# Low parts of v and y moved from VectorE to GpSimd, and the v statistics and the decay rate moved earlier

### What does this kernel compute?

```python
def rglru_sgu_mixer(h, w_in, conv_w, conv_b, w_r, b_r, w_i, b_i, lam, ln_g, ln_b, w_s, b_s, w_out):
    z = h @ w_in
    a_x, a_g, b_u, b_v = jnp.split(z, 4, axis=-1)
    a_x = causal_dwconv(a_x, conv_w, conv_b)
    y_a = rg_lru(a_x, w_r, b_r, w_i, b_i, lam) * jax.nn.gelu(a_g)
    y_b = spatial_gating(jax.nn.gelu(b_u), jax.nn.gelu(b_v), ln_g, ln_b, w_s, b_s)
    return jnp.concatenate([y_a, y_b], axis=-1) @ w_out
```

### Which lines change?

The low parts of y (eight tiles) and of the first two tiles of v are written by GpSimd, placed among its weight units, instead of VectorE. On VectorE the statistics of v come ahead of the decay operations, the decay rate is worked out ahead of the first norm's statistics, the low parts of v come ahead of the first recurrence, and each later recurrence comes one turn earlier. On ScalarE the root of v's variance comes ahead of the four roots of the decay, and one weight unit ahead of two tiles of y. TensorE waits for the two halves of v on two semaphores (`v_lo`, `v_lo_dve`); the hunk that declares the second is left out here.

```diff
--- before.py
+++ after.py
...
@@ -364,6 +364,16 @@
             for c in range(3, U_AG0):
                 split_lo(c)
 
+            def v_split_lo(n):
+                pool.wait_ge(v_hi, n + 1)
+                nc.gpsimd.tensor_tensor(mxl[:, n], vg[:, n], mxh[:, n], ALU.subtract).then_inc(v_lo, 1)
+
+            def y_split_lo(s):
+                y = Y_ORDER[s]
+                pool.wait_ge(y_hi, s + 1)
+                nc.gpsimd.tensor_tensor(yl[:, y], (rec if y < MT_A else vg)[:, y % MT_A], yh[:, y],
+                                        ALU.subtract).then_inc(y_lo, 1)
+
             pool.wait_ge(raw_in[U_SGU % RAW], 16 * (U_SGU // RAW + 1))
             pool.wait_ge(w_lo, U_AG0)
             nc.gpsimd.memset(raw[CHUNK:P, U_SGU % RAW].rearrange("p (g i) -> p g i", g=GROUPS)[:, :, 0:CHUNK],
@@ -371,9 +381,24 @@
 
             pool.wait_ge(sgu_masked, 1)
             split_lo(U_AG0)
-            for c in range(U_SGU, 3 * RAW):
+            v_split_lo(0)
+            v_split_lo(1)
+            split_lo(U_SGU)
+            split_lo(U_AG1)
+            split_lo(U_AG1 + 1)
+            y_split_lo(0)
+            y_split_lo(1)
+            split_lo(U_AG1 + 2)
+            y_split_lo(2)
+            y_split_lo(3)
+            assert U_OUT == 3 * RAW
+            y_split_lo(4)
+            for m in range(1, MT_A):
+                split_lo(U_OUT + m - 1)
+                y_split_lo(4 + m)
+            for c in range(U_OUT + MT_A - 1, 4 * RAW):
                 split_lo(c)
-            with pool.Fori(0, UNITS // RAW - 3) as turn:
+            with pool.Fori(1, UNITS // RAW - 3) as turn:
                 for c in range(3 * RAW, 4 * RAW):
                     split_lo(c, turn)
 
@@ -480,11 +505,11 @@
                 act.wait_ge(ix_done, m + 1)
                 nc.scalar.activation(expm[:, m], rec[:, m], ACT.Tanh, scale=lru_rate[:, m:m + 1]).then_inc(tanh_done, 1)
             split_hi(U_BU + 3)
+            act.wait_ge(ln_var_done, 1)
+            nc.scalar.activation(ln_rstd, ln_var, ACT.Sqrt).then_inc(ln_root, 1)
             for m in range(MT_A):
                 act.wait_ge(expm_done, m + 1)
                 nc.scalar.activation(expm[:, m], expm[:, m], ACT.Sqrt, scale=-1.0).then_inc(expm_root, 1)
-            act.wait_ge(ln_var_done, 1)
-            nc.scalar.activation(ln_rstd, ln_var, ACT.Sqrt).then_inc(ln_root, 1)
             split_hi(U_BU + 4)
             for n in range(4):
                 act.wait_ge(ln_affine, n + 1)
@@ -509,9 +534,11 @@
                 nc.scalar.activation(yh[:, Y_ORDER[s]], src[:, Y_ORDER[s] % MT_A], ACT.Copy).then_inc(y_hi, 1)
 
             split_hi(U_AG0 + 3)
-            for s in range(4):
-                split_y(s)
+            split_y(0)
+            split_y(1)
             split_hi(U_SGU + 3)
+            split_y(2)
+            split_y(3)
             gelu_gate(0)
             split_y(4)
             for m in range(1, MT_A):
@@ -735,7 +762,6 @@
             dve.wait_ge(par_in, 16)
             link(ts(lru_rate, lam, -1.0, None, ALU.mult))
             tt(ln_var, lam, lru_rate, ALU.max).then_inc(lam_abs, 1)
-            statistics(0)
 
             def decay_rate():
 
@@ -752,6 +778,9 @@
                 link(stt(lru_rate, ln_rstd, 2.0, lru_rate, ALU.mult, ALU.add))
                 ts(lru_rate, lru_rate, -8.0, None, ALU.mult).then_inc(rate_done, 1)
 
+            decay_rate()
+            statistics(0)
+
             def scaled_out(unit, dst):
 
                 index = unit if unit < U_GATES else unit - 1 if unit <= U_AG0 else unit - 2
@@ -782,22 +811,20 @@
             conv_lo(MT_A - 1)
             for m in range(MT_A):
                 scaled_out(U_BV + m, vg[:, m])
-            decay_rate()
             for m in range(MT_A):
 
                 dve.wait_ge(gate_sig, 2 * m + 2)
                 tt(axc[:, m], axc[:, m], expm[:, m], ALU.mult).then_inc(ix_done, 1)
-            for m in range(MT_A):
-
-                dve.wait_ge(tanh_done, m + 1)
-                link(tt(rec[:, m], decay[:, m], decay[:, m], ALU.mult))
-                stt(expm[:, m], rec[:, m], 1.0, expm[:, m], ALU.add, ALU.mult).then_inc(expm_done, 1)
-
             for n in range(4):
                 dve.wait_ge(tr_mm, n + 1)
                 link(nc.vector.bn_stats(bn6[:, n], bank[SIDE_BANKS[n]][:]))
                 link(nc.vector.bn_aggr(ln_mv[:, n], bn6[:, n]))
             ts(ln_var, ln_mv[:, :, 1], EPS, None, ALU.add).then_inc(ln_var_done, 1)
+            for m in range(MT_A):
+
+                dve.wait_ge(tanh_done, m + 1)
+                link(tt(rec[:, m], decay[:, m], decay[:, m], ALU.mult))
+                stt(expm[:, m], rec[:, m], 1.0, expm[:, m], ALU.add, ALU.mult).then_inc(expm_done, 1)
             dve.wait_ge(ln_root, 1)
             link(nc.vector.reciprocal(ln_rstd, ln_rstd))
             link(tt(ln_tmp, ln_rstd, ln_rstd, ALU.mult))
@@ -821,13 +848,11 @@
 
             def v_split_lo(n):
                 dve.wait_ge(v_hi, n + 1)
-                tt(mxl[:, n], vg[:, n], mxh[:, n], ALU.subtract).then_inc(v_lo, 1)
-
-            recurrence(0)
-            v_split_lo(0)
-            v_split_lo(1)
+                tt(mxl[:, n], vg[:, n], mxh[:, n], ALU.subtract).then_inc(v_lo_dve, 1)
+
             v_split_lo(2)
             v_split_lo(3)
+            recurrence(0)
             scaled_out(U_BU + 1, gu[:, 1])
             scaled_out(U_BU + 2, gu[:, 2])
 
@@ -835,11 +860,6 @@
 
                 dve.wait_ge(gelu_g, m + 1)
                 tt(rec[:, m], rec[:, m], axp[:, 0:T], ALU.mult).then_inc(y_prod, 1)
-
-            def y_split_lo(s):
-                src = rec if Y_ORDER[s] < MT_A else vg
-                dve.wait_ge(y_hi, s + 1)
-                tt(yl[:, Y_ORDER[s]], src[:, Y_ORDER[s] % MT_A], yh[:, Y_ORDER[s]], ALU.subtract).then_inc(y_lo, 1)
 
             for gp in range(GROUPS // 2):
                 for half in range(2):
@@ -866,17 +886,15 @@
                 if gp == 0:
                     scaled_out(U_BU + 3, gu[:, 3])
             scaled_out(U_AG0, axp[:, 0:T])
-            for s in range(4):
-                y_split_lo(s)
+            recurrence(1)
             gated_product(0)
             for m in range(1, MT_A):
 
                 dve.wait_ge(y_prod, 4 + m)
                 scaled_out(U_AG1 + m - 1, axp[:, 0:T])
-                recurrence(m)
-                y_split_lo(3 + m)
+                if m < MT_A - 1:
+                    recurrence(m + 1)
                 gated_product(m)
-            y_split_lo(3 + MT_A)
 
             def residual_tiles(first_unit, stage):
                 for m in range(KT):
@@ -1192,7 +1210,7 @@
                     pe.wait_ge(w_lo, U_AG1 + 1)
                     tiles(bank[MIX_BANKS[(U_AG1 - 2) % 4]][:], U_AG1, range(4), True, False, (xh, xl))
                 if item < 2:
-                    pe.wait_ge(v_lo, 2 * half + 2)
+                    pe.wait_ge(v_lo_dve if half else v_lo, 2)
                 if item < 4:
                     pe.wait_ge(ln_norm, item + 1)
                 else:
```

More of the change, by code:

```diff
@@ L225, in trunk @@
             sem(n) for n in ("tr_mm", "ln_var_done", "ln_root", "ln_norm", "ln_affine", "v_hi", "v_lo"))
-        sgu_masked, sgu_mm, sgu_free, gelu_u, gelu_g, y_prod, y_hi, y_lo = (
-            sem(n) for n in ("sgu_masked", "sgu_mm", "sgu_free", "gelu_u", "gelu_g", "y_prod", "y_hi", "y_lo"))
+        v_lo_dve, sgu_masked, sgu_mm, sgu_free, gelu_u, gelu_g, y_prod, y_hi, y_lo = (
+            sem(n) for n in ("v_lo_dve", "sgu_masked", "sgu_mm", "sgu_free", "gelu_u", "gelu_g", "y_prod", "y_hi", "y_lo"))
         up_free, conv_done, silu_done, prod_done, act_hi, act_lo = (
```

### What did one profiled run look like?

How to read it: one execution, slowest core, us unless ns; L and a number is a source line. 1 busy time by engine, 2 the same in 40 slices (tenths; PEclk the granted TensorE clock), 3 DMA queues, 4 the chain that set the end, 5 groups by cost and what they waited for, 6 DMA issues and landing times.

```text
span 1148.0 us, 15559 instructions
## 1 busy us (share of the span) xinstructions
PE 1116.6 (97%) x5215; PEld 921.9 (80%) x5215; DVE 687.7 (60%) x1091; ACT 430.2 (37%) x658; POOL 521.3 (45%) x401
## 2 busy tenths in 40 slices
PE   7999799999999999999999999999999999999996
PEld 5887588888888888778788888888888888887785
DVE  5879865766666652222667776675766666641113
ACT  5284343332223232323556565544232232232321
POOL 4444563544444445554333323274444444445552
PEclk8998899999999999999999999999999999999998
DMA  8282222332233223323233222132332232232302
GB/s 274 84 257 74 74 92 76 109 109 92 91 97 104 91 92 110 110 94 107 92 101 102 75 90 90 39 110 85 104 105 91 91 104 97 91 106 96 110 19 74
DMA packets 37589, 115.08 MB, mean 100 GB/s; under 512 B 4753, under 2 KB 7441, under 8 KB 37553
## 3 DMA queue, kind: packets, MB, share of 16 engines
q1 hardware_dynamic: 35376, 110.41, 29.2%
q10 hardware_dynamic: 2176, 4.19, 1.2%
HBM read 112.19 MB, written 6.59 MB: 103 GB/s over the span
## 4 chain that ended last, share of the span: by engine, by line
PE 34%; issue 33%; POOL 22%; DVE 1%; POOLq 0%; ACT 0%; DVEq 0%
POOL wl L346 12%; PE bank L1078 11%; PE bank L1079 11%; PE bank L1080 11%; POOL wl L345 10%; DVE x L1071 0%; PE bank L1264 0%; POOLq L343 0%; PE bank L1263 0%; PE bank L1311 0%; POOLq L376 0%; ACT wh L399 0%; PE bank L1303 0%; PE bank L1304 0%; PE bank L1125 0%
## 5 line engine op out<-in xcount | busy, mean ns | idle before, releaser
L345 POOL TENSOR_TENSOR wl<-raw,wh 128x512 fp32r<-128x512 f32 x191 | 253.8, 1329 | 600.3 <-ACT wh L399 600.3
L1078 PE MATMUL bank<-xh,wh 128*128 128x512 f32 x1008 | 397.0, 394 | 6.8 <-DVE xl L695 6.7
L1080 PE MATMUL bank<-xh,wl 128*128 128x512 f32 x1008 | 393.3, 390 | 0.0
L1079 PE MATMUL bank<-xl,wh 128*128 128x512 f32 x1008 | 393.2, 390 | 0.0
L399 ACT ACTIVATE wh<-raw 128x1024 fp32r<-128x1024 f32 x191 | 202.2, 1059 | 364.3 <-PE bank L1080 318.8
L346 POOL TENSOR_TENSOR wl<-raw,wh 128x512 fp32r<-128x512 f32 x191 | 265.5, 1390 | 0.0
L1078 PEld LDWEIGHTS bank<-xh,wh 128*128 128x128 f32 x1008 | 190.0, 188 | 49.4 <-DVE xl L695 7.9
L1080 PEld LDWEIGHTS bank<-xh,wl 128*128 128x128 f32 x1008 | 189.7, 188 | 40.2
L1079 PEld LDWEIGHTS bank<-xl,wh 128*128 128x128 f32 x1008 | 190.1, 189 | 37.9
L1078 PE MATMUL bank<-ah,wh 128*128 128x512 f32 (+1 forms) x357 | 136.2, 381 | 0.0
L1079 PE MATMUL bank<-al,wh 128*128 128x512 f32 (+1 forms) x357 | 134.4, 376 | 0.0
(11 more groups left out here) (195 smaller groups left out, 1114.9 us busy)
## 6 DMA issues: line engine op xcount, KB each, us to landing
raw<-weights SPq DMA_DIRECT2D x191, 512.0 KB, 3.3
bias_scratch<-ext_scratch SPq DMA_DIRECT2D x1, 4096.0 KB, 18.8
bias<-bias_scratch ACTq DMA_DIRECT2D x8, 512.0 KB, 3.6
x<-x_in SPq DMA_DIRECT2D x8, 256.0 KB, 5.9
out<-x SPq DMA_DIRECT2D x4, 384.0 KB, 3.0
raw<-weights SPq DMA_DIRECT2D x2, 256.0 KB, 3.4
out<-x SPq DMA_DIRECT2D x2, 256.0 KB, 2.2
lng<-ln_g SPq DMA_DIRECT2D x1, 256.0 KB, 9.6
```

Of the source, the lines that this page charges most:

```text
L345: nc.gpsimd.tensor_tensor(low[:, 0:FIRST], raw[:, c % RAW, 0:FIRST], high[:, 0:FIRST], ALU.subtract)
L1078: nc.tensor.matmul(dst, w_hi_part, m_hi, start=first, stop=False)
L1079: nc.tensor.matmul(dst, w_hi_part, m_lo, start=False, stop=False)
L1080: return nc.tensor.matmul(dst, w_lo_part, m_hi, start=False, stop=last)
```

### What were the times without the change?

| | |
|---|---|
| time, median of 3 runs (lowest to highest) | 1150.55 us (1150.32 to 1150.84) |
| the profiled execution: its own time, its span | 1149.86 us, 1148.0 us |
| PE busy | 1116.6 us (97%) |
| VectorE (DVE), GpSimd (POOL), ScalarE (ACT) busy | 687.7, 521.3, 430.2 us |
| mean granted TensorE clock, 1 being full speed | 0.986 |

### What happened to the run time?

Run time stayed within half a per cent, down by 0.44%.

The changed kernel takes 1145.77 us (median of 5 runs, 1144.64 to 1146.64) against 1150.55 us before: a ratio of 0.9956, 95% interval 0.9944 to 0.9969, or 4.8 us less. The profiled executions differ by 3.2 us (1146.64 against 1149.86 us, spans of 1144.8 and 1148.0 us); the one of after is the slowest of its five.

A forecast was written before the change was run, and what follows sets the result against it. TensorE was taken to set the pace, losing some 12.3 us in two stops, idle and at half clock, waiting for operands VectorE writes. Taking back 9 of these gave 1141.5 us, range 1137.5 to 1147.5 us.

The forecast's parts named there:

- The first stop of TensorE: TensorE idle 2.10 and 0.62 us between 95 and 105 us, waiting for low parts of v; expected to vanish.
- The normalisation 4 us earlier: On VectorE, the normalisation of v, which started at 85.66 us, should start about 4 us earlier.
- the SGU additions 4 to 5 us earlier: On VectorE, the SGU additions should begin 4 to 5 us earlier.
- All low parts of y to GpSimd: GpSimd takes all eight; its twelve operations, about 21 us from 111 us, end near 132 us instead of beyond 135 us.
- One wait of 2 to 3 us left: Of TensorE's second stop, one wait of 2 to 3 us stays ahead of the seventh tile of y.
- the feared loss: Decay-rate operations, some 3 us, delay first column roots, stop PE near 30 us; GpSimd's queue no faster: about 1154 us; slower 0.07.

### Why was the prediction right, and where it was off?

The forecast was 1141.5 us, 9 us less, and 4.8 us came: the side was right and the time lies in the stated range, near its slow end, but the size was nearly double. The range, as wide as the forecast gain, held; the sum behind it did not.

Main cause of the gain: the normalisation of v starts 2.3 us earlier (83.36 us instead of 85.66 us), since the statistics of v, put ahead of the decay operations, fill a time of 2.9 us in which VectorE waited for ScalarE. That starts the SGU additions, the bias additions behind the spatial mixing, 2.2 us sooner (37.79 us after the last projection of v instead of 39.95; in all five kernels that have this part of the change it is 37.75 to 37.82 us). With this part, the two low parts of v on GpSimd, the early decay rate and the early recurrences alone the kernel took 1147.59 us, 3.2 us less than before. No run undid the statistics by themselves; the traces give them the 2.2 us, as from the normalisation to the SGU additions it is 17.7 us against 17.5 us although two subtractions left VectorE. Another 1.3 us came from the steps between there and the seventh tile of y, which the end of the stage waits for (33.18 us instead of 34.47). GpSimd's share in the work on y is no part of the gain, since with y's low parts back on VectorE the kernel took 1143.89 us, 1.9 us less than the changed one.

- The first stop of TensorE, ahead of the spatial mixing, vanishes: right, with 2.6 us of idle time gone and the clock at 1.00. But the sum counted it as time won. It was won only as far as VectorE also came sooner: TensorE reached the output projection 5 us earlier and waited there 4.47 and 2.07 us. With the 4.47 us stop cut to 1.48 us by writing that weight unit earlier, the kernel took 1146.35 us, no less.
- The normalisation 4 us earlier, the SGU additions 4 to 5 us earlier: the mechanism held, the size was halved, to 2.3 us and 2.1 us by the start times. The forecast took the statistics out of VectorE's way whole, and the root of the variance was there in time, at 81.2 us. But the statistics last 3.9 us and the wait that they fill was 2.9 us, so the decay operations began 1.0 us later (75.96 us against 74.99 us); and GpSimd's weight unit stretched two of them, to 1.78 and 1.68 us, where before it stretched one, to 1.80 us, and the others took 0.69 us: another 1.0 us.
- All low parts of y to GpSimd, its queue of them ending near 132 us: this step failed. The seventh came at 134.2 us and the eighth at 138.4 us. The prediction timed GpSimd's queue, with the stretching of instructions side by side priced in for GpSimd alone; the queue was waiting for VectorE (1.3 us idle ahead of each tile of the recurrence, through ScalarE's high part), and VectorE for it. A turn of VectorE's chain (projection, product, scan and gated product of one tile of the recurrence) went from 6.0 to 6.4 us though a subtraction had left it; with GpSimd's weight work beside it cut to a few columns it went to 4.6 us, and with the subtraction back on VectorE to 6.0 us.
- One wait of 2 to 3 us left, ahead of the seventh tile of y: it was there, 2.07 us, but not the only one, as the wait of 4.47 us ahead of the output projection's first weight unit shows. The half clock behind it was left out of the sum; the stretch from there to the first residual addition took 7.99 us, where it took 6.47 us at full clock with y's low parts back on VectorE.
- The decay rate ahead of the first norm's statistics, the feared loss: its sixteen operations did end late, the reciprocal of the first root started at 30.38 us instead of 29.70 and TensorE stopped for 0.3 us, but the first projection left PSUM at 33.28 us against 33.17. It cost about 0.1 us. It gained nothing that the traces show either: where the operations had stood, VectorE now waits 4.08 us for ScalarE, and the last product of the input gate ends 8.9 us after the last projection of v in both kernels.

VectorE and GpSimd take turns where VectorE has two operands in SBUF: the scan of 1.23 us took 2.17 us when GpSimd had started first, and ended 1.08 us after GpSimd's instruction did. That is what the Trainium skill says, in "SBUF — State Buffer", section "SBUF: two separate sides": a VectorE operation with two inputs in SBUF and a GpSimd operation that reads SBUF share a port pair as an exclusive lock, whoever starts first keeps it for the whole instruction, and the other blocks. "Perfetto Trace Analysis" of the Trainium skill, section "Optimizing Scalar/DVE Operations", warns that moving work between these two might not help; here the eight low parts of y moved to GpSimd cost 1.9 us.

Two things stay open. The parts are not shown to add up, as the clock behind the stop ahead of the seventh tile of y depends on all of them together; and the 1.6 us by which the medians differ more than the two profiled runs have no trace of their own. Two of the five runs of the changed kernel, at 1144.64 and 1144.81 us, had a mean clock of 0.991 against 0.988 in the profiled run, so it is probably the clock there too, which no trace shows.

### What carries over to other kernels?

Before a tile of two-operand work is moved from VectorE to GpSimd, look at what both engines do in that stretch: where GpSimd is already reading SBUF, the tile comes back as longer steps on VectorE. A better place for GpSimd's other work (here one weight unit written earlier) took the 4.69 us of four subtractions to 2.50 us with nothing moved; alone that was worth 1.1 us, only just clear of none. A stop of the main engine is worth only what the chain behind the next stop lets through, so sum a change along the chain that sets the end and not over the idle times. And count the clock behind the last stop.

### What did the runs show of the hardware?

- The granted clock made two nearly equal stops differ: behind 1.45 us of idle time TensorE worked at 2.4 GHz, behind 2.07 us it began at 1.2 GHz, with a stop of about 4.5 us that had ended 8 to 9 us earlier in both kernels, and the same work took 6.47 and 7.99 us.
- VectorE's scan shares the fate of its other two-operand steps beside GpSimd: 1.23 us alone or when started first, 2.17 to 2.20 us when one of GpSimd's instructions of 512 columns had started.
- Two low parts on VectorE beside GpSimd took 3.48 us, and four with GpSimd idle 2.50 us.
- What a blocked VectorE step still needs, once GpSimd's instruction has ended, is a little less than its time alone: the 0.69 us product and the gated product ended 0.55 us behind it, the 1.23 us scan 1.08 us behind it.
